# A decoder layer on one core: the first norm's transposes inside other products, the first expert product in a new order, the last norm's rows spread by TensorE

## The chip, the cores and the metric

The kernel runs on one core of one Trainium2 chip. The metric is the device time of one execution in microseconds (us); lower is better. Engines: PE is TensorE (PEld its weight loads), DVE VectorE, ACT ScalarE, POOL GpSimd, SP the engine that here only issues transfers (DMA). SPq and ACTq are the DMA queues that SP and ACT issue on.

## What is computed

One layer, for 256 tokens of width 1024, all in float32:

```
x = layer_norm(alpha*x + mixer(x) @ w_out)          # 16 attention heads
x = layer_norm(alpha*x + cross_attention(x, mem))   # 4 heads, 256 memory tokens
x = layer_norm(alpha*x + moe(x))                    # 32 experts, each token uses its top 4

h = xb @ w_gate_up[e] + b_gate_up[e];  g, u = h[:, :1024], h[:, 1024:]
g = min(g, 7);  u = clip(u, -7, 7)
y = ((u + 1) * g * sigmoid(1.702*g)) @ w_down[e] + b_down[e]
```

Each expert has 8 MB of gate/up weights and 4 MB of down weights. All 32 experts are computed, each for up to 64 tokens, so 384 MB of expert weights are read once.

## The kernel before

The program is written engine by engine; each engine works off its own list in order and waits on semaphores. Nothing is scheduled automatically.

**Front part.** The weights of mixer, memory attention and their output projections come in groups of 512 columns (2 MB) into six ring slots. `MIXER` and `CROSS` are tables that set the order of TensorE's products. The mixer's output projection is `wo0`, `wo1` (two column halves, each for token tile 0 and 1), and `cv1` tile 0, a product of the memory, follows it. Then the first norm's result (`x1`, in `reg_v`) is transposed, 16 transposes of 128x128 (`x1T`, four banks), and copied with gain and bias into `reg_bc` by ACT (channels 0 to 511, `xT_copy`) and DVE (the rest). The next product, `cq0`, reads `reg_bc`. POOL later applies gain and bias to `x1` itself.

**Router.** After the cross attention's output projection (`co0`, `co1`) DVE adds the residual and takes statistics; PE transposes the residual (`rT`), a router product in four parts follows (`rpart`, `router`), then DVE's logits, top 4 (`mask`), rank of each token within its expert (`rank`, a product on PE) and `places` (a 0/1 matrix `S`). PE gathers each expert's tokens with `S` from `x2`, the second norm's result (`gain2`, `scale_and_bias2` make its tile 1).

**Experts.** An expert is six chunks of 2 MB: four of gate/up (two rows of 128 channels each, so k = 0..7) and two of down. `ORDER` names nine slots of 2 MB (ring and three areas that the front part no longer needs). A chunk is loaded by SP as soon as the chunk before it in its slot has been used; SP issues in order. In the first expert pair the order is `OPENING`; the first row (k = 0) of expert 0 lies in a lent area (`reg_k`, 1 MB), so that half of its slot takes half of a later chunk early. `opened` counts the first products of expert 0, by which halves of slots come free; `chunks_used` and `gu_done` count later ones. `biases` adds the experts' gate/up bias by one product per bank before the weights' products.

**End.** The last pair (`final_pair`) gets its last down chunk in pieces; DVE, ACT and POOL then norm the sum, for which the third norm's gain and bias lie in `x_nat` on all 128 partitions, read by two transfers of 512 KB each that repeat the row for each partition.

Of the kernel before, what the change touches and what calls it, by code (L numbers as in the profile page):

```python
# [8 lines left out]
P = 128  # L9
D = 1024  # L10
T = 256
TT = T // P
KD = D // P
# [161 lines left out]
def hybrid_layer(nc, x, mem, w_in, b_forget, w_mix_out, rel_bias, ln1_g, ln1_b, w_cq, w_ck, w_cv, w_co,  # L175
# [9 lines left out]
    with ctx:  # L185
# [162 lines left out]
        lent_in, ahead_in, ahead2_in, opened = sem("lent_in"), sem("ahead_in"), sem("ahead2_in"), sem("opened")  # L348
# [12 lines left out]
        tile_done, further_done = sem("tile_done"), sem("further_done")  # L361
        nmr3_ready, xhat3_ready = sem("nmr3_ready"), sem("xhat3_ready")
# [72 lines left out]
        def _(sp):  # L435
# [79 lines left out]
            wait_opening(1)  # L515
            load_half(NSLOT + 1, 1, slot_in[1])
            for n in range(NSLOT + 2, OPEN * 2 * CH):
                wait_opening(n - NSLOT)
                load_chunk(*OPENING[n], n)
# [41 lines left out]
        def _(pool):  # L561
# [47 lines left out]
            pool.wait_ge(ln_in[2], 32)  # L609
# [10 lines left out]
        def _(act):  # L620
# [91 lines left out]
            def xT_copy(tag, i, tt):  # L712
# [3 lines left out]
                for k in range(4):  # L716
# [6 lines left out]
            std(0, 0)  # L723
            std(0, 1)
            act.wait_ge(nmr1_ready, 1)
            nc.scalar.activation(x1[:, 1, HALF:D], x1[:, 1, HALF:D], ACT.Identity, scale=rstd[:, 0, 1, 1:2],
                                 bias=nmr[:, 1:2]).then_inc(xhat_act, 1)
            evac_projection("cv1", 0)
            xT_copy("x1T", 0, 0)
            xT_copy("x1T", 0, 1)  # L730
# [33 lines left out]
            copy(("rT", 1, 0), rT[:, 0:4, :], four(("rT", 1, 0)))  # L764
            std(1, 1)
# [33 lines left out]
            load_ln(2, ln3_g, ln3_b)  # L799
# [15 lines left out]
            pair(NE // 2 - 1, last=True)  # L815
            act.wait_ge(tables_ready, 1)
# [21 lines left out]
        def _(dve):  # L838
# [115 lines left out]
            def residual(i, src, dst, groups, tag):  # L954
# [14 lines left out]
                dve.wait_ge(lncol_in, 64)  # L969
                for tt in range(TT):  # L970

# [9 lines left out]
            wait_filled(dve, ("o", NH // 2 - 1))  # L981
            residual(0, x_nat, x1, ("wo0", "wo1"), "x1T")
# [38 lines left out]
            def rT_copy(tt):  # L1021
                name = ("rT", tt, 1)
                copy(name, rT[:, 4:8, :], B(name)[:, :].rearrange("p (k t) -> p k t", k=4))
# [39 lines left out]
            rT_copy(0)  # L1063
# [31 lines left out]
            rT_copy(1)  # L1095
            scaled(1)
            rpart_copy(1)
# [11 lines left out]
            dve.wait_ge(ln_in[1], 32)  # L1109
            gain2(0)  # L1110
            logits(1)
# [141 lines left out]
            dve.wait_ge(ln_in[2], 32)  # L1253
# [11 lines left out]
        def _(pe):  # L1265
# [42 lines left out]
            def tokens_out(g, tt, src, arrived=None, between={}):  # L1308
# [12 lines left out]
                fill(last, name)  # L1321

# [60 lines left out]
            for what, *item in MIXER:  # L1383
                if what == "p":
# [5 lines left out]
                    elif g[:2] == "ck":  # L1390
# [50 lines left out]
            def transpose_normed(tag, src, i):  # L1441
                for tt in range(TT):
                    for half in range(2):
# [427 lines left out]
```

## Time and profile before

| | |
|---|---|
| time, median of 3 runs | 1207.15 us (1206.78 to 1207.22) |
| time of the profiled execution | 1207.5 us |
| its span, first to last instruction | 1205.6 us, so 1.9 us lie around it |
| busy: PE, DVE, ACT, POOL | 1148.1, 221.0, 132.7, 49.7 us |
| moved by DMA | 446.63 MB, mean 370 GB/s |
| share of the chain that ended last | PE 61%, DMA 35% |

Matmuls show as two records each, and their ends are modelled. A time in brackets is the engine's idle time just before and what ended it. PEclk is the granted clock of TensorE as a share of full speed (1.00 is 2.4 GHz, 0.50 is 1.2 GHz). A DMA issue names how many, how much and the median time from issue to landing.

### The profile page before, as it was taken

How to read it: one execution, taken by the hardware profiler on the slowest of the kernel's cores; microseconds unless marked ns; L12 is line 12 of the kernel's file. 1: busy time of each engine (PE TensorE's matmuls, PEld its weight loads, DVE VectorE, ACT ScalarE, POOL GpSimd, SP SyncE). 2: the span in 40 equal slices, each digit the busy share in tenths (PEclk: the TensorE clock that was granted, in tenths of full speed). 3: DMA queues.
4: the chain of work that ended last, by engine and by line, in shares of the span. 5: the costliest groups of instructions: out<-in, count | busy, mean ns of one | idle time of the engine just before them, and what ended most of it. 6: DMA issues, size and time to landing. Idle time of an engine off the chain costs nothing.

```text
span 1205.6 us, 12958 instructions
## 1 busy us (share of the span) xinstructions
PE 1148.1 (95%) x5354; PEld 521.5 (43%) x5354; DVE 221.0 (18%) x560; ACT 132.7 (11%) x280; POOL 49.7 (4%) x56
## 2 busy tenths in 40 slices
PE   9999999999999999999999999898989899999986
PEld 7686746754434343433333443333333333333322
DVE  1233112224211111121111111111111111111114
ACT  2133102221100000001000000000000000000001
POOL 0232003010000000000000000000000000000001
PEclk9999999999999999999999999999999999999998
DMA  9953333397999999999999999999999999999995
GB/s 351 315 209 140 138 120 132 134 354 301 430 426 428 427 427 425 429 430 427 427 430 427 427 427 429 428 429 428 428 428 429 428 428 429 429 428 428 429 427 210
DMA packets 55411, 446.63 MB, mean 370 GB/s; under 512 B 10273, under 2 KB 11441, under 8 KB 30161
## 3 DMA queue, kind: packets, MB, share of 16 engines
q1 hardware_dynamic: 52912, 439.96, 87.9%
q10 hardware_dynamic: 2464, 6.18, 1.4%
q8 instruction: 26, 0.43, 0.1%
q14 instruction: 9, 0.07, 0.0%
HBM read 445.06 MB, written 1.07 MB: 370 GB/s over the span
## 4 chain that ended last, share of the span: by engine, by line
PE 61%; DMA 35%; DVE 2%; issue 1%; ACT 0%; SPq 0%
DMA ring<-in_w_gate_up 32%; PE bank L1673 22%; PE bank L1317 9%; PE bank L1698 9%; PE bank L1304 8%; DMA ring<-in_w_down 3%; PE bank L1557 3%; PE bank L1618 2%; PE bank L1633 1%; PE bank L1338 1%; PE bank L1744 1%; PE bank L1687 1%; PE bank L1502 1%; PE bank L1480 1%; DMA ring<-in_w_in 1%
## 5 line engine op out<-in xcount | busy, mean ns | idle before, releaser
L1673 PE MATMUL bank<-ring,PT 128*64 128x512 f32 x1848 | 409.2, 594 | 30.2 <-DMA ring<-in_w_gate_up 30.2
L1673 PEld LDWEIGHTS bank<-ring,PT 128*64 128x64 f32 x1848 | 129.7, 137 | 303.6 <-issue 242.4
L1166 DVE TENSOR_SCALAR reg_k<-bank 128x512 f32<-128x512 f32 x32 | 22.1, 692 | 455.0 <-PE bank L1673 455.0
L1304 PE MATMUL bank<-reg_bc,ring 128*128 128x256 f32 x448 | 99.7, 381 | 1.8 <-ACT reg_bc L717 1.8
L786 ACT ACTIVATE reg_v<-reg_k 128x512 f32<-128x512 f32 x30 | 18.9, 630 | 690.7 <-DVE reg_k L1166 690.7
L1698 PE MATMUL bank<-reg_q,NCt 128*64 128x512 f32 x400 | 92.5, 605 | 0.0
L1304 PEld LDWEIGHTS bank<-reg_bc,ring 128*128 128x128 f32 x448 | 84.2, 190 | 15.8 <-issue 4.8
L1698 PE MATMUL bank<-reg_bc,NCt 128*64 128x512 f32 x400 | 90.1, 592 | 0.0
L1557 PEld LDWEIGHTS bank<-L,reg_a 128*128 128x128 f32 x512 | 62.9, 196 | 24.8 <-issue 23.5
L1557 PE MATMUL bank<-L,reg_a 128*128 128x128 f32 x512 | 69.3, 288 | 1.0 <-DVE L L1080 0.7
L1197 DVE COPY reg_v<-bank 128x512 f32<-128x512 f32 x28 | 19.4, 692 | 269.0 <-PE bank L1698 269.0
L1618 PE MATMUL bank<-reg_v,reg_k 64*128 64x512 f32 x256 | 63.6, 615 | 0.1
L1317 PE MATMUL bank<-ring,reg_bc 128*128 128x512 f32 x128 | 56.1, 594 | 0.0
L1698 PEld LDWEIGHTS bank<-reg_q,NCt 128*64 128x64 f32 x400 | 26.8, 138 | 63.2 <-issue 53.3
L1698 PEld LDWEIGHTS bank<-reg_bc,NCt 128*64 128x64 f32 x400 | 28.7, 137 | 57.1 <-issue 57.1
L612 POOL TENSOR_TENSOR reg_a<-reg_a,x_nat 128x512 f32<-128x512 f32 x1 | 1.3, 1262 | 916.9 <-ACT reg_a L830 916.9
L1633 PE MATMUL bank<-L 64*128 64x512 f32 x128 | 36.6, 650 | 0.0
L1317 PEld LDWEIGHTS bank<-ring,reg_bc 128*128 128x128 f32 x128 | 24.1, 190 | 29.0 <-issue 28.9
L1698 PE MATMUL bank<-ring,NCt 128*64 128x512 f32 x160 | 35.4, 595 | 0.0
L1618 PEld LDWEIGHTS bank<-reg_v,reg_k 64*128 64x128 f32 x256 | 21.9, 186 | 31.0 <-issue 28.4
L1317 PE MATMUL bank<-ring,reg_k 128*128 128x512 f32 x64 | 28.7, 597 | 0.0
L1687 PE MATMUL bank<-K,reg_k 128*128 128x128 f32 x128 | 22.2, 296 | 6.0 <-DVE reg_k L1174 6.0
(230 smaller groups left out, 693.1 us busy)
## 6 DMA issues: line engine op xcount, KB each, us to landing
ring<-in_w_gate_up SPq DMA_DIRECT2D x115, 2048.0 KB, 23.6
reg_bc<-in_w_down SPq DMA_DIRECT2D x26, 2048.0 KB, 20.7
reg_q<-in_w_down SPq DMA_DIRECT2D x25, 2048.0 KB, 19.2
ring<-in_w_down SPq DMA_DIRECT2D x9, 2048.0 KB, 19.0
ring<-in_w_in SPq DMA_DIRECT2D x5, 2048.0 KB, 17.7
reg_kv<-in_w_gate_up SPq DMA_DIRECT2D x5, 2048.0 KB, 18.5
reg_q<-in_w_gate_up SPq DMA_DIRECT2D x4, 2048.0 KB, 14.8
ring<-in_w_down SPq DMA_DIRECT2D x7, 1024.0 KB, 7.8
```

The lines of the kernel that those rows point to most:

```text
L786: nc.scalar.activation(sig, gbuf, ACT.Sigmoid, scale=SW_ALPHA).then_inc(sig_ready, 1)
L1166: nc.vector.tensor_scalar(gbuf, banks[0][:, :], LIMIT, None, ALU.min).then_inc(g_ready, 1)
L1197: nc.vector.tensor_copy(ysb[:, i, :], xy_ps[:, :]).then_inc(y_sb, 1)
L1304: last = mm(B(name)[:, a * T:(a + 1) * T], w[:, k, c:c + P], src[:, k, :], start=(k == 0), stop=(k == KD - 1))
L1317: last = mm(B(name)[:, :], src[:, k, tt * P:(tt + 1) * P], w[:, k, :], start=(k == 0), stop=(k == KD - 1))
L1338: last = mm(B(("qf", j))[:, a * T:(a + 1) * T], group_tile("qf")[:, k, c:c + P], reg_b[:, k, :], start=(k == 0 and a == 0), stop=(k == KD ...
L1557: last = mm((xy_ps, tr_ps)[half][:, j * P:(j + 1) * P], x2[:, tt, d:d + GUJ * (P - 1) + 1:GUJ], S[:, tt, :], start=(tt == 0 and j == 0), s ...
L1618: last = mm(acc[tt][half][:, :], SgT[rows, i, tt * P:(tt + 1) * P], ysb[rows, i, :], start=opens, stop=False, skip_group_check=True)
L1633: mm(ps[:, :], bsel[rows, i, :], bgu[rows, :], start=True, stop=False, skip_group_check=True)
L1673: last = mm(ps[half * CAP:(half + 1) * CAP, :], xgT[:, k, i * CAP:(i + 1) * CAP], w[:, j, col:col + HALF], start=False, stop=(k == KD - 1) ...
L1687: last = nc.tensor.transpose(tr_ps[:, j * P:(j + 1) * P], ubuf[:, j:j + DNJ * (P - 1) + 1:DNJ], ident)
L1698: last = mm(xy_ps[half * CAP:(half + 1) * CAP, :], hT[:, a:a + CAP], w[:, j, half * HALF:(half + 1) * HALF], start=(k == 0), stop=(k == KD ...
```

## The change

Five things change.

1. The 16 transposes of the first norm stand inside other products: tile 0's after the sixth of eight products of `wo0` tile 1, tile 1's after the fifth of `cv1` tile 0. ACT and DVE copy each tile's result at once.
2. The second residual transpose of tile 1 (`rT`) is copied by ACT, no longer by DVE, and DVE does `gain2(0)` before `rpart_copy(1)` and `scaled(1)`.
3. The first gate/up product of expert 0 runs over k = 1, 2, 3, 0, 4, 5, 6, 7 (it was 1, 0, 2, 3, ...); its bias products stand in it before k = 6 (they stood before the rank of tile 1). One rank product stands ahead of the wait for the mask.
4. SP loads one more chunk in halves, each as its half of a slot comes free: four counts of `opened` where there were two.
5. The third norm's gain and bias are read as one row of 4 KB each, and in the last pair PE spreads them over the partitions (a product of a row of ones with the row, two for each of gain and bias), and ACT copies the result into `x_nat`.

```diff
             load_half(NSLOT + 1, 0, ahead2_in)
-            wait_opening(1)
+            sp.wait_ge(opened, 3)
             load_half(NSLOT + 1, 1, slot_in[1])
-            for n in range(NSLOT + 2, OPEN * 2 * CH):
+            sp.wait_ge(opened, 4)
+            load_half(NSLOT + 2, 0, ahead3_in)
+            wait_opening(2)
+            load_half(NSLOT + 2, 1, slot_in[2])
+            for n in range(NSLOT + 3, OPEN * 2 * CH):
...
             std(0, 0)
+            xT_copy("x1T", 0, 0)
...
                                  bias=nmr[:, 1:2]).then_inc(xhat_act, 1)
+            xT_copy("x1T", 0, 1)
             evac_projection("cv1", 0)
-            xT_copy("x1T", 0, 0)
-            xT_copy("x1T", 0, 1)
...
             copy(("rT", 1, 0), rT[:, 0:4, :], four(("rT", 1, 0)))
+            copy(("rT", 1, 1), rT[:, 4:8, :], four(("rT", 1, 1)))
...
-            load_ln(2, ln3_g, ln3_b)
+            act.dma_start(x_nat[0:1, 0, :], ln3_g).then_inc(ln_in[2], 16)
+            act.dma_start(x_nat[0:1, 1, :], ln3_b).then_inc(ln_in[2], 16)
...
             pair(NE // 2 - 1, last=True)
+            for r in range(2):
+                act.wait_ge(ln3_rows, r + 1)
+                for half, ps in enumerate((gate_ps, up_ps)):
+                    nc.scalar.activation(x_nat[:, r, half * HALF:(half + 1) * HALF], ps[:, :], ACT.Copy).then_inc(ln3_spread, 1)
...
                                                 ALU.subtract, ALU.mult).then_inc(xhat_ready, 1)
-                dve.wait_ge(lncol_in, 64)
-                for tt in range(TT):
                     name = (tag, tt, 1)
...
             residual_half(1, x1, x1, ("co0", 1), 1, 0)
-            rT_copy(0)
+            rT_copy()
...
             variance(1, 1)
-            rT_copy(1)
-            scaled(1)
-            rpart_copy(1)
...
             dve.wait_ge(ln_in[1], 32)
+            dve.wait_ge(var_ready, TT + 2)
             gain2(0)
+            rpart_copy(1)
+            scaled(1)
             logits(1)
...
-            dve.wait_ge(ln_in[2], 32)
+            dve.wait_ge(ln3_spread, 4)
             gain3(0, 0)
...
+            def transpose_normed(tt):
+                for half in range(2):
+                    name = ("x1T", tt, half)
+                    wait_bank(pe, name)
+                    if (tt, half) == (1, 1):
+                        pe.wait_ge(xhat_act, 1)
+                    else:
+                        pe.wait_ge(xhat_ready, tt * 2 + half + 1)
+                    for j in range(4):
+                        k = 4 * half + j
+                        last = nc.tensor.transpose(B(name)[:, j * P:(j + 1) * P], x1[:, tt, k * P:(k + 1) * P], ident)
+                    fill(last, name)
...
+                    elif (g, j) == ("cv1", 0):
+                        tokens_out(g, j, memT, between={4: [lambda: transpose_normed(1)]})
...
+                    elif (g, j) == ("wo0", 1):
+                        tokens_out(g, j, oT, between={5: [lambda: transpose_normed(0)]})
...
+            def rank_of_first_tile():
+                wait_bank(pe, ("rank", 1))
+                mm(B(("rank", 1))[:, 0:NE], one, M[:, 0, :], start=True, stop=False)
...
-                wait_bank(pe, name)
-                if tt == 1:
-                    mm(B(name)[:, 0:NE], one, M[:, 0, :], start=True, stop=False)
+                if tt == 0:
+                    wait_bank(pe, name)
...
-            def biases(n, i, banks=(gate_ps, up_ps)):
+            def biases(n, i, banks=(gate_ps, up_ps), opens=True):
...
-                    mm(ps[:, :], bsel[rows, i, :], bgu[rows, :], start=True, stop=False, skip_group_check=True)
+                    mm(ps[:, :], bsel[rows, i, :], bgu[rows, :], start=opens, stop=False, skip_group_check=True)
...
-                opening = stage == "open" and type(p) is int and p == 0
-                for n, k in enumerate([1, 0] + list(range(2, KD)) if opening and i == 0 else range(KD)):
+                for k in range(KD):
...
-                    if n % GUJ == 0:
+                    if j == 0:
...
-                    if opening and (i, k) == (0, 0):
-                        pe.wait_ge(lent_in, 16)
-                        w = lent
...
-                    if opening and (i, n) in ((0, 0), (0, 2)):
-                        last.then_inc(opened, 1)
-                    elif n % GUJ == GUJ - 1 and k < KD - 1:
+                    if j == GUJ - 1 and k < KD - 1:
...
+                last.then_inc(gu_done, 1)
+            def first_gate_up():
+                pe.wait_ge(xgTa_sb, 1)
+                for n, k in enumerate((1, 2, 3, 0, 4, 5, 6, 7)):
+                    if k == 4:
+                        pe.wait_ge(xgTb_sb, 1)
+                    c, j = k // GUJ, k % GUJ
+                    if k == 0:
+                        pe.wait_ge(lent_in, 16)
+                        w = lent
+                    else:
+                        w = chunk(0, 0, c, "open")
+                    if k == 6:
+                        pe.wait_ge(bgu_in, 64)
+                        biases(0, 0, opens=False)
+                    for ps, c0 in zip((gate_ps, up_ps), (0, F)):
+                        for half in range(2):
+                            col = c0 + half * HALF
+                            last = mm(ps[half * CAP:(half + 1) * CAP, :], xgT[:, k, 0:CAP],
+                                      w[:, j, col:col + HALF], start=(n == 0), stop=(k == KD - 1), skip_group_check=True)
+                    if k in (1, 2, 3, 4):
+                        last.then_inc(opened, 1)
+                    elif k == 0:
+                        last.then_inc(chunks_used, 2)
+                    elif k == 5:
+                        last.then_inc(chunks_used, 1)
...
-                gate_up(0, 0, "open")
+                first_gate_up()
                 biases(1, 1, acc[0])
...
+            def spread_ln3(r):
+                if r == 0:
+                    pe.wait_ge(ln_in[2], 32)
+                    pe.wait_ge(gu_read, NE)
+                else:
+                    pe.wait_ge(ln3_spread, 2)
+                for half, ps in enumerate((gate_ps, up_ps)):
+                    last = mm(ps[:, :], one[0:1, :], x_nat[0:1, r, half * HALF:(half + 1) * HALF], start=True, stop=True)
+                last.then_inc(ln3_rows, 1)
...
+                def second_result():
+                    transpose_h(p * 2 + 2)
+                    spread_ln3(0)
...
-                final_down(p, 0, xy_ps, hT, lambda: transpose_h(p * 2 + 2))
+                final_down(p, 0, xy_ps, hT, second_result)
+                spread_ln3(1)
...
             wait_evacuated(pe, ("rpart", 0))
-            pe.wait_ge(bgu_in, 64)
-            biases(0, 0)
+            rank_of_first_tile()
             rank(1)
```

PE around the first norm, before. L1317 is a product of tokens (`wo0`, `wo1` from `reg_q`, `cv1` from `reg_bc`), L1452 the transposes, L1304 `cq0`:

```order
L1317 MATMUL bank<-ring,reg_bc 128x512 x16
L1317 MATMUL bank<-ring,reg_q 128x512 x32
L1317 MATMUL bank<-ring,reg_bc 128x512 x8
L1452 MATMUL bank<-K,reg_v 128x128 x16
L1304 MATMUL bank<-reg_bc,ring 128x256 x32
```

and of the change (L1327, L1343, L1314 are the same three):

```order
L1327 MATMUL bank<-ring,reg_bc 128x512 x16
L1327 MATMUL bank<-ring,reg_q 128x512 x22
L1343 MATMUL bank<-K,reg_v 128x128 x8
L1327 MATMUL bank<-ring,reg_q 128x512 x10
L1327 MATMUL bank<-ring,reg_bc 128x512 x5
L1343 MATMUL bank<-K,reg_v 128x128 x8
L1327 MATMUL bank<-ring,reg_bc 128x512 x3
L1314 MATMUL bank<-reg_bc,ring 128x256 x32
```

The sixteen transposes that stood between `cv1` and `cq0` now stand as two groups of eight, inside `wo0` tile 1 and inside `cv1` tile 0.

PE from the gather of the first tokens to the second expert's product, before. L1557 is the gather, L1633 the biases, L1547 and L1549 the rank, L1673 gate/up:

```order
L1557 MATMUL bank<-L,reg_a 128x128 x4
L1633 MATMUL bank<-L 128x512 x2
L1547 MATMUL bank<-M,K 128x32
L1549 MATMUL bank<-M,K 128x32
L1557 MATMUL bank<-L,reg_a 128x128 x8
L1673 MATMUL bank<-ring,PT 64x512 x4
L1673 MATMUL bank<-reg_k,PT 64x512 x4
L1673 MATMUL bank<-ring,PT 64x512 x24
L1633 MATMUL bank<-L 128x512 x2
L1673 MATMUL bank<-reg_q,PT 64x512 x8
```

and of the change (L1571 gather, L1647 biases, L1556 and L1563 rank, L1712 first product, L1685 later ones):

```order
L1571 MATMUL bank<-L,reg_a 128x128 x4
L1556 MATMUL bank<-M,K 128x32
L1563 MATMUL bank<-M,K 128x32
L1571 MATMUL bank<-L,reg_a 128x128 x8
L1712 MATMUL bank<-ring,PT 64x512 x12
L1712 MATMUL bank<-reg_k,PT 64x512 x4
L1712 MATMUL bank<-ring,PT 64x512 x8
L1647 MATMUL bank<-L 128x512 x2
L1712 MATMUL bank<-ring,PT 64x512 x8
L1647 MATMUL bank<-L 128x512 x2
L1685 MATMUL bank<-reg_q,PT 64x512 x8
```

The biases of expert 0 left the place before the rank and stand before the last eight products (k = 6, 7) of the first product; the lent row comes fourth.

PE in the last pair from the first expert's down product on, before (L1744 down, L1687 transposes of the second expert's result, L1618 the sum over tokens):

```order
L1673 MATMUL bank<-reg_q,PT 64x512 x8
L1744 MATMUL bank<-reg_bc,NCt 64x512 x8
L1687 MATMUL bank<-K,reg_k 128x128 x4
L1744 MATMUL bank<-ring,NCt 64x512 x8
L1744 MATMUL bank<-ring,PT 64x512 x4
L1618 MATMUL bank<-reg_v,reg_k 128x512 x2
```

and of the change (L1782, L1725, L1632 are the same; L1797 spreads a row):

```order
L1685 MATMUL bank<-reg_q,PT 64x512 x8
L1782 MATMUL bank<-reg_bc,NCt 64x512 x8
L1725 MATMUL bank<-K,reg_k 128x128 x4
L1797 MATMUL bank<-x_nat,K 128x512 x2
L1782 MATMUL bank<-ring,NCt 64x512 x8
L1797 MATMUL bank<-x_nat,K 128x512 x2
L1782 MATMUL bank<-ring,PT 64x512 x4
L1632 MATMUL bank<-reg_v,reg_k 128x512 x2
```

Two pairs of products of one row with 512 columns are new, one behind the transposes and one behind the rest of that down product.

## Rows read from the trace of the kernel before

**Rows 1.** Busy by stretch: its us; PE, PEld, DVE, ACT, POOL; PEclk; DMA share; GB/s.
```profile
280.00:285.00 5.00, 3.79 (x24) 2.83 (x25) 4.56 (x17) 2.71 (x6) 0.95 (x1) 1.00 1.04 442
286.00:288.00 2.00, 2.00 (x14) 1.18 (x14) 1.14 (x9) 0.68 (x2) 0.00 (x0) 1.00 0.13 41
310.00:1170.00 860.00, 822.75 (x3955) 317.79 (x3953) 131.27 (x309) 62.66 (x106) 0.00 (x0) 1.00 1.01 428
```

**Rows 2.** The chain that ended last: start us, us, what; two of its steps.
```profile
281.88 1.06 PE bank L1633 x4
...
1143.17 37.66 DMA ring<-in_w_down
```

**Rows 3.** Instructions in order of time, in the tail, 1179 to 1182 us.
```profile
1179.63 0.75 PE L1687 MATMUL bank<-K,reg_k 128*128 128x128 f32 x4
1180.42 0.60 ACT L795 ACTIVATE PT<-bank 128x512 f32<-128x512 f32 x1 [4.31 <-PE bank L1687]
...
1180.88 1.51 PE L1744 MATMUL bank<-ring,NCt 128*64 128x512 f32 x6 [0.49 <-DMA ring<-in_w_down]
```

**Rows 4.** Instructions in order of time, around the first norm, 184.7 to 195.6 us.
```profile
184.79 7.03 PE L1317 MATMUL bank<-ring,reg_bc 128*128 128x512 f32 x16
...
187.53 0.81 ACT L726 ACTIVATE reg_v<-reg_v,nmr,rstd 128x512 f32<-128x512 f32 x1 [0.55 <-DVE nmr L963]
...
191.65 1.91 PE L1452 MATMUL bank<-K,reg_v 128*128 128x128 f32 x16
...
195.38 0.45 PE L1304 MATMUL bank<-reg_bc,ring 128*128 128x256 f32 x1 [1.82 <-ACT reg_bc L717]
```

**Rows 5.** Instructions in order of time, before the first expert product and in it.
```profile
280.03 0.29 DVE L848 COPY PT<-bank 128x128 f32<-128x128 f32 x1
...
280.24 0.74 DVE L1100 SCALAR_TENSOR_TENSOR reg_a<-reg_v,mv,x_nat 128x512 f32<-128x512 f32 x1
...
283.53 0.19 DVE L1054 TENSOR_TENSOR RK<-bank,M 128x32 f32<-128x32 f32 x1 [0.19 <-PE bank L1549]
...
284.24 1.21 PE L1557 MATMUL bank<-L,reg_a 128*128 128x128 f32 x8 [0.74 <-DVE L L1080]
...
286.82 1.94 PE L1673 MATMUL bank<-ring,PT 128*64 128x512 f32 x8
288.59 1.89 PE L1673 MATMUL bank<-reg_k,PT 128*64 128x512 f32 x8
```

**Rows 6.** The queue of SP in order of time: when loads are issued.
```profile
288.80 5.48 SPq L474 DMA_DIRECT2D ring<-in_w_down  x3
...
300.82 0.33 SPq L468 DMA_DIRECT2D ring<-in_w_gate_up  x1
...
335.78 0.33 SPq L468 DMA_DIRECT2D ring<-in_w_gate_up  x1
```

**Rows 7.** Loads issued at 267.29, 277.20, 288.80, 309.63, 324.20, 335.78: KB, us to landing.
```profile
ring<-in_w_gate_up SPq DMA_DIRECT2D x1, 2048.0 KB, 7.6
...
reg_k<-in_w_gate_up SPq DMA_DIRECT2D x1, 1024.0 KB, 5.0
...
ring<-in_w_down SPq DMA_DIRECT2D x1, 1024.0 KB, 7.5
x_nat<-in_ln_b ACTq DMA_DIRECT2D x1, 512.0 KB, 9.2
...
reg_bc<-in_w_gate_up SPq DMA_DIRECT2D x1, 2048.0 KB, 12.3
...
ring<-in_w_gate_up SPq DMA_DIRECT2D x1, 2048.0 KB, 17.3
...
ring<-in_w_gate_up SPq DMA_DIRECT2D x1, 2048.0 KB, 10.6
```

**Rows 8.** Busy time by stretch, around 636 us, columns as in the first group.
```profile
636.00:637.00 1.00, 0.54 (x5) 0.54 (x6) 0.96 (x10) 0.00 (x0) 0.00 (x0) 1.00 1.00 426
638.00:642.00 4.00, 4.00 (x12) 0.91 (x10) 0.00 (x0) 0.24 (x1) 0.00 (x0) 0.57 0.98 418
```

More of the change, by code:

```diff
@@ L347, in hybrid_layer @@
         slot_in = [sem(f"slot_in{n}") for n in range(NSLOT)]
-        lent_in, ahead_in, ahead2_in, opened = sem("lent_in"), sem("ahead_in"), sem("ahead2_in"), sem("opened")
+        lent_in, ahead_in, ahead2_in = sem("lent_in"), sem("ahead_in"), sem("ahead2_in")
+        ahead3_in, opened = sem("ahead3_in"), sem("opened")
         piece_in = [sem(f"piece_in{j}") for j in range(len(PIECES))]
@@ L361, in hybrid_layer @@
         tile_done, further_done = sem("tile_done"), sem("further_done")
+        ln3_rows, ln3_spread = sem("ln3_rows"), sem("ln3_spread")
         nmr3_ready, xhat3_ready = sem("nmr3_ready"), sem("xhat3_ready")
@@ L607, in _ @@
             nc.gpsimd.memset(bdn, 0.0).then_inc(moe_zeroed, 1)
-            pool.wait_ge(ln_in[2], 32)
+            pool.wait_ge(ln3_spread, 4)
             pool.wait_ge(xhat3_ready, 1)
@@ L981, in _ @@
             wait_filled(dve, ("o", NH // 2 - 1))
+            dve.wait_ge(lncol_in, 64)
             residual(0, x_nat, x1, ("wo0", "wo1"), "x1T")
@@ L1019, in scaled, with rT_copy @@
                                                op0=ALU.mult, op1=ALU.add).then_inc(nmr_ready, 1)
-            def rT_copy(tt):
-                name = ("rT", tt, 1)
+            def rT_copy():
+                name = ("rT", 0, 1)
                 copy(name, rT[:, 4:8, :], B(name)[:, :].rearrange("p (k t) -> p k t", k=4))
@@ L1439, in _ @@
                                 skip_group_check=True), ("qk", h))
-            def transpose_normed(tag, src, i):
-                for tt in range(TT):
-                    for half in range(2):
-                        name = (tag, tt, half)
-                        wait_bank(pe, name)
-                        if (tt, half) == (1, 1):
-                            pe.wait_ge(xhat_act, 1)
-                        else:
-                            pe.wait_ge(xhat_ready, tt * 2 + half + 1)
-                        for j in range(4):
-                            k = 4 * half + j
-                            last = nc.tensor.transpose(B(name)[:, j * P:(j + 1) * P], src[:, tt, k * P:(k + 1) * P], ident)
-                        fill(last, name)
             def normed_arrived(tag):
@@ L1460, in normed_arrived @@
                 return arrived
-            transpose_normed("x1T", x1, 0)
             for what, *item in CROSS:
@@ L1541, in router @@
                 fill(mm(B(name)[:, 0:NE], rsb[:, tt, :], K[:, C_STK:C_STK + NE], start=True, stop=True), name)
+            def rank_of_first_tile():
+                wait_bank(pe, ("rank", 1))
+                mm(B(("rank", 1))[:, 0:NE], one, M[:, 0, :], start=True, stop=False)
             def rank(tt):
                 name = ("rank", tt)
-                wait_bank(pe, name)
-                if tt == 1:
-                    mm(B(name)[:, 0:NE], one, M[:, 0, :], start=True, stop=False)
+                if tt == 0:
+                    wait_bank(pe, name)
                 pe.wait_ge(mask_ready, tt + 1)
@@ L1643, in chunk @@
                         pe.wait_ge(ahead2_in, 16)
+                    elif n == NSLOT + 2:
+                        pe.wait_ge(ahead3_in, 16)
                 elif stage == "loop":
@@ L1848, in _ @@
                 gather(0)
+                pe.wait_ge(ln3_spread, 4)
                 biases(NE, 0)
```

## The prediction

> **What bounds the kernel now.** I read four views, in this order: busy time by stretch, the chain that ended last, the instructions in order of time at three places, and the queue of SP with the landing times. By stretch, the DMA engines are busy from 310 to 1170 us with a share of 1.01 at 428 GB/s, while between 286 and 288 they are nearly empty (0.13) [rows 1]. So from about 290 us on the end is set by how early the stream of expert weights gets going and how many bytes it still has, even where PE never rests. The chain agrees: its last step before the tail is a load of down weights that was issued at 1143.17 and landed 37.66 us later, at 1180.83 [rows 2]. PE had finished the transposes at 1180.38 and waited 0.49 us for it [rows 3]; from there on PE, then DVE, run to the end. So the time is the moment at which that load lands plus a tail bound by PE. Every edit has to be read as a shift of one or the other.
>
> What starts the stream? The loads from 288.80 on are each released by a part of the first product, which starts at 286.82 [rows 5, 6]. PE's own path sets that start: products up to `cv1`, the transposes, `cq0` and so on.
>
> **First edit, the first norm's transposes.** Before, the 16 transposes follow `cv1`, and `cq0` starts at 195.38 after 1.82 us of idle PE, waiting for ACT's copies [rows 4]. The transposes cost PE the same wherever they stand, so what can go is 1.82. Is the input there in time? `cv1`'s eight products take 7.03, so 0.88 each; the fifth ends 4.4 us after its start. The last of the normed values was ready at 187.53 + 0.81 = 188.34, 3.55 us after the start of `cv1` at 184.79 [rows 4]. It waits 0.85 us less, so nothing. The copies for which PE waited 1.82 us were those of both tiles; only tile 1's are left, with the three products behind the transposes (2.6 us) to cover them. Gain 1.8, at most 1.82, at least 0 if the copies are still waited for.
>
> **Second and third edits, up to the first product.** DVE ran `rpart_copy` at 280.03, `gain2(0)` at 280.24, and was late for the gather, which idled 0.74 us [rows 5]. `rpart_copy` waits for PE, which first finishes a gather, so a faster copy of the transpose wins nothing. Now `gain2(0)` (0.74) fills that wait, but `scaled(1)` comes behind `rpart_copy`; the two orders are about equal. With the biases (1.06, at 281.88) [rows 2] gone and one rank product ahead of the mask, the rank no longer makes DVE wait the 0.19 us at 283.53 [rows 5]. I take 0.1; the ends are 0 and 0.3. So the first product starts 1.8 + 0.1 = 1.9 us earlier, at 284.9.
>
> The biases cost nothing before, since PE waited for DVE anyway. In the first product nothing covers them: 1.06 us on PE. From k = 6 on PE is therefore only 1.9 - 1.06 = 0.84 us earlier than before.
>
> **Fourth and fifth edits, the stream.** One k of the product takes 288.59 - 286.82 = 1.77 us [rows 5]. A load alone needs 5.0 us for 1 MB and 7.6 for 2 MB; a queued one lands 2.45 us per MB behind the one before it (1.049 MB at 428 GB/s) [rows 1, 7]. Before, the first half was issued at 288.80 and took 7.5, not 5.0, because the third norm's two rows, repeated for 128 partitions (2 x 512 KB), came in between; the second of them took 9.2 us [rows 7]. Now these are 8 KB. The halves are released after products 1, 2, 3, 5 and 6, the next full chunk at the end of the product. Issues: 286.9, 288.7, 290.4, 294.0, 295.7, then 300.82 - 0.84 = 299.98 [rows 6]. Landings: 291.9, 294.35, 296.8, 299.25, 301.7, then max(301.7 + 4.9, 299.98 + 7.6) = 307.6, then 4.9 each: 312.5, 317.4. The last of these is the load that was issued at 309.63 and landed at 321.9 [rows 7]. So the stream is 4.5 us ahead.
>
> It does not keep all of it. The load issued at 324.20 landed at 341.5, and the next was issued only at 335.78, when PE freed its slot; it landed at 346.4 after 10.6 us [rows 6, 7]. A lone load takes 7.6, so here the stream has 3.0 us in hand, not more. With PE 0.84 earlier: issue 334.94, landing no earlier than 342.5; the queue would have allowed 341.5 - 4.5 + 4.9 = 341.9. The gain is 346.4 - 342.5 = 3.9 us. Behind it the stream runs at full share to the end, so the load that ends the chain also lands 3.9 earlier. The ends: 4.5 if the lone price there is under 7.0, and 2.0 with no gain in the first two edits.
>
> The Trainium skill, "DMA: Bandwidth & Descriptors", section "Anatomy of one DMA", fits about 2.0 us plus bytes at 436 GB/s, so 6.8 us for 2 MB, on another issuing path than the one used here. By that the stream would keep all 4.5 us and the sum below would be 0.6 lower; the row's 7.6 goes first.
>
> **The tail.** A spread is two products with 512 columns. That each has one row instead of 128 is no known saving here, so I price it by `cv1`'s products: 2 x 0.88 = 1.77 us [rows 4]. The first pair stands behind the transposes that end at 1180.38, where only 0.49 us of waiting covers it [rows 3]: +1.28. The second stands behind the rest of the first down product, where PE waits for nothing: +1.77. Its own wait, for ACT's two copies of 0.60 each [rows 3], lies beside four k of the down product and costs nothing; without that cover it would be up to 1.2. Behind it stand the second down product and the sums, so it all lands on the end: 3.05 us. Lower end: if the two products of a pair ran side by side, as the two of the biases do (1.06 for both) [rows 2], 0.57 + 1.06 = 1.6. Upper end, with the copies uncovered: 4.2.
>
> **Sum.** -3.9 + 3.05 = -0.85 us on the profiled 1207.5, so 1206.65. The median of the runs shown is 0.35 lower, hence 1206.3.
>
> **A fall of TensorE's clock** is what speaks most against this. At 636 us, in a stretch where PE was busy 0.54 with small products, the clock was still 1.00, and right behind it, from 638 to 642, the granted clock was 0.57 on average (near the level of 1.2 GHz, then back to 2.4): 4 x 0.43 = 1.7 us lost [rows 8]. Between 280 and 285 PE was busy 3.79 of 5 us, with the biases in it, and kept 1.00 [rows 1]; without them it is about 2.7 of 5. The Trainium skill, "TensorE: Matmul & The Clock Gate", Part 1, says that the clock follows how busy PE has just been; the row at 638 agrees. By that rule the first product may run slow, by the rows of 280 to 285 not; I give the fall one chance in four or so.
>
> **Rivals.**
> - Clock falls once at the first product: 1.7 us on PE, so PE is 0.86 later than before at 335.78, the stream keeps 10.6 - 7.6 - 0.86 = 2.1, and the sum is -2.1 + 3.05 = +0.95: 1208.1. Chance 0.25.
> - Slower: the same clock stays low long enough to cost 3.4 us (twice what rows 8 show). PE is 2.56 later at 335.78, the stream keeps 0.45, the sum is +2.6: 1209.75. It decides from a loss of 3.2 us on. For it: the thin stretch now has two waits in a row. Against: the run before shows only falls that cost 1.7. Chance 0.09.
> - Faster: the spread's pairs run side by side (1.6 in place of 3.05) and the stream keeps 4.5, for both of which a row stands at one end: -2.9, so 1204.25. Against: both products of a pair use the same row. Chance 0.16.
> - The transposes' gain doesn't come (PE waits in `cv1` as long as it waited behind it): PE is 0.96 later at 335.78, the stream keeps 2.0, +1.05: 1208.2. Against: 0.85 us in hand. Chance 0.04.
>
> **How the numbers follow.** My forecast has 0.46, and its own range is 1205.3 to 1207.5. Less than 0.2% (2.4 us: below 1204.74 or above 1209.56) can hardly be told from no change. Faster is the third rival, 0.16; slower the second, 0.09; the forecast and the two others are within, 0.75. A range from 1204.0 to 1209.0 leaves out the slower rival and some of the faster one, under 0.2.
>
> **What would show it.** `cq0` starts near 193.6 without an idle time before it; the first product near 284.9, with PEclk 1.00; the load that took 7.5 us takes near 5.0; the load issued near 335 takes near 7.6 us; DMA share stays at 1.01 behind it; the last down load lands near 1177; PE then shows two pairs of 1.77 us, and the time from that landing to the end is 3 us longer than before (24.8). I am wrong if the spread products hide or cost less, if the clock falls, or if PE waits anywhere between 195 and 335 where it did not.

## The result, and the profile after

The changed kernel is slower: 1211.33 us in the median of 11 runs (1208.91 to 1212.50), the kernel before 1207.22 on the same chip (1206.75 to 1208.47, 11 runs). The ratio is 1.0032 (95% interval 1.0024 to 1.0041), so +3.9 us (2.9 to 4.9) where -0.85 was forecast. The profiled execution took 1210.61 us, 0.7 below the median; its span is 1208.7, so +3.1 on the one of before, and all traces below are read against that +3.1. I go through it in the prediction's order.

**The first norm** went as forecast. The chain of the changed kernel around `cq0` (compare [rows 4]):

```profile
190.04 0.87 PE bank L1343 x8
190.92 2.58 PE bank L1327 x6
193.50 13.81 PE bank L1314 x64
```

The transposes (L1343), the last three products of `cv1` (L1327) and `cq0` (L1314) follow each other without a wait; `cq0` starts 1.88 us earlier.

**Before the first expert product** the clock fell. The changed kernel by stretch, columns as in [rows 1]:

```profile
280.00:282.00 2.00, 0.45 (x3) 0.34 (x3) 1.93 (x7) 1.65 (x3) 0.00 (x0) 1.00 1.03 442
282.00:284.00 2.00, 2.00 (x10) 1.98 (x11) 1.90 (x9) 0.28 (x1) 0.00 (x0) 0.61 0.97 418
284.00:286.00 2.00, 2.00 (x9) 1.49 (x10) 0.91 (x8) 0.79 (x2) 0.00 (x0) 0.54 0.03 8
```

Its instructions in order of time (compare [rows 5]):

```profile
280.75 0.41 PE L1563 MATMUL bank<-M,K 128*128 128x32 f32 x2 [0.85 <-DVE M L1057]
...
281.96 3.53 PE L1571 MATMUL bank<-L,reg_a 128*128 128x128 f32 x16 [0.80 <-DVE L L1090]
...
285.42 2.56 PE L1712 MATMUL bank<-ring,PT 128*64 128x512 f32 x10
```

The stretch without the biases kept PE busy for 0.45 of 2 us (two waits for DVE, 0.85 and 0.80), and from 282 to 286 the granted clock was 0.61 and 0.54, close to the level of 1.2 GHz. The eight gather products (16 records) took 3.53 us; the same line takes 2.08 for 16 records at full clock (in the tail's chain below). The gathers start 2.28 us earlier than before (281.96 against 284.24 in [rows 5]), which is more than the forecast 1.9; 0.88 of that is lost in them, and the first product starts at 285.42, 1.40 us earlier than before.

The first product in the chain that ended last, before:

```profile
286.89 13.88 PE bank L1673 x64
```

and in the change, with the biases (L1647) in it:

```profile
285.49 10.64 PE bank L1712 x48
296.13 1.06 PE bank L1647 x4
297.19 3.58 PE bank L1712 x16
```

**The stream.** SP's queue of the changed kernel in order of time (compare [rows 6]):

```profile
287.59 8.91 SPq L476 DMA_DIRECT2D ring<-in_w_down  x5
300.81 0.33 SPq L470 DMA_DIRECT2D ring<-in_w_gate_up  x1
```

Three loads of the changed kernel, issued at 296.17, 300.81 and 335.78 (KB, us to landing; compare [rows 7]):

```profile
ring<-in_w_down SPq DMA_DIRECT2D x1, 1024.0 KB, 7.7
ring<-in_w_gate_up SPq DMA_DIRECT2D x1, 2048.0 KB, 10.6
ring<-in_w_gate_up SPq DMA_DIRECT2D x1, 2048.0 KB, 9.8
```

The full load behind the first product is issued at 300.81, as before (300.82 in [rows 6]), and lands at 311.4. The one of 335.78 lands at 345.6, only 0.8 us earlier than before. The changed kernel by stretch from there:

```profile
302.00:306.00 4.00, 4.00 (x22) 1.35 (x20) 2.25 (x8) 0.17 (x1) 0.00 (x0) 1.00 0.95 322
306.00:310.00 4.00, 4.00 (x21) 1.47 (x20) 0.00 (x0) 0.60 (x1) 0.00 (x0) 1.00 0.99 377
```

The DMA engines count as busy (0.95, 0.99) but move 322 and 377 GB/s, not the 428 of [rows 1]. Before, with the same two loads issued at the same moments (300.82 and 305.46), the same stretches were

```profile
302.00:306.00 4.00, 4.00 (x22) 1.35 (x20) 2.25 (x8) 0.18 (x1) 0.00 (x0) 1.00 1.03 438
306.00:310.00 4.00, 4.00 (x21) 1.48 (x20) 0.00 (x0) 0.60 (x1) 0.00 (x0) 1.00 0.99 422
```

What differs is the load ahead: before, that was one of 2 MB which landed at 306.6; in the change it is a half which landed at 303.9.

**The tail**, from the chain that ended last (compare [rows 2, 3]):

```profile
1128.78 2.08 PE bank L1571 x16
...
1139.44 36.18 DMA reg_bc<-in_w_down
1175.76 3.65 PE bank L1782 x16
...
1180.10 1.91 PE bank L1797 x4
1182.01 3.58 PE bank L1782 x16
1185.59 1.91 PE bank L1797 x4
1187.50 1.87 PE bank L1782 x8
```

L1797 is the spread, L1782 the down products. Before, the second half of the first down product began at 1180.88; now it begins at 1182.01, and behind the second spread pair the end is 3.1 us later than before. Of the stream's lead 0.3 us is left here. The last full down load, in SP's queue,

```profile
1142.88 0.33 SPq L470 DMA_DIRECT2D ring<-in_w_down  x1
```

is issued 0.29 us earlier than in [rows 2] and takes 37.7 us again. In between the lead over the kernel before wanders: 1.0 us at most (the load that lands at 660) and, just before the end, -0.6 at one load (1151); what makes it wander is open.

### The profile page after: what moved, and what is told of

It reads as the page before. It is cut to its first block, busy times and chain, and to the rows that moved or that the text cites. A ratio compares the mean times of both kernels' runs of the same rounds, so it can differ in the third digit from the quotient of the medians.

```text
span 1208.7 us, 12981 instructions
## 1 busy us (share of the span) xinstructions
PE 1152.6 (95%) x5362; PEld 523.9 (43%) x5362; DVE 219.5 (18%) x559; ACT 135.7 (11%) x285; POOL 49.7 (4%) x56
## 4 chain that ended last, share of the span: by engine, by line
PE 62%; DMA 35%; DVE 2%; issue 1%; SPq 0%; ACT 0%; DVEq 0%
DMA ring<-in_w_gate_up 31%; PE bank L1685 21%; PE bank L1327 9%; PE bank L1736 9%; PE bank L1314 8%; PE bank L1571 3%; DMA reg_bc<-in_w_down 3%; PE bank L1632 2%; PE bank L1647 1%; PE bank L1782 1%; PE bank L1712 1%; PE bank L1361 1%; PE bank L1725 1%; PE bank L1513 1%; PE bank L1491 1%
## 5 line engine op out<-in xcount | busy, mean ns | idle before, releaser
L1685 PE MATMUL bank<-ring,PT 128*64 128x512 f32 x1792 | 396.5, 594 | 31.0 <-DMA ring<-in_w_gate_up 31.0
L1685 PEld LDWEIGHTS bank<-ring,PT 128*64 128x64 f32 x1792 | 126.0, 137 | 296.3 <-issue 235.8
L1314 PE MATMUL bank<-reg_bc,ring 128*128 128x256 f32 x448 | 99.6, 381 | 0.0
L1314 PEld LDWEIGHTS bank<-reg_bc,ring 128*128 128x128 f32 x448 | 84.3, 190 | 14.3 <-issue 3.2
L1571 PEld LDWEIGHTS bank<-L,reg_a 128*128 128x128 f32 x512 | 64.1, 199 | 24.4 <-issue 23.5
L1571 PE MATMUL bank<-L,reg_a 128*128 128x128 f32 x512 | 70.4, 291 | 0.8 <-DVE L L1090 0.8
L1632 PE MATMUL bank<-reg_v,reg_k 64*128 64x512 f32 x256 | 63.6, 615 | 0.1
L1327 PE MATMUL bank<-ring,reg_bc 128*128 128x512 f32 x128 | 56.3, 594 | 0.0
L1647 PE MATMUL bank<-L 64*128 64x512 f32 x128 | 37.1, 656 | 0.0
L1327 PEld LDWEIGHTS bank<-ring,reg_bc 128*128 128x128 f32 x128 | 24.0, 190 | 28.5 <-issue 28.4
L1632 PEld LDWEIGHTS bank<-reg_v,reg_k 64*128 64x128 f32 x256 | 21.9, 186 | 31.0 <-issue 28.4
L1327 PE MATMUL bank<-ring,reg_k 128*128 128x512 f32 x64 | 28.7, 597 | 0.0
L1725 PE MATMUL bank<-K,reg_k 128*128 128x128 f32 x128 | 22.2, 296 | 6.0 <-DVE reg_k L1184 6.0
```

Source lines behind the costliest of these rows:

```text
L1314: last = mm(B(name)[:, a * T:(a + 1) * T], w[:, k, c:c + P], src[:, k, :], start=(k == 0), stop=(k == KD - 1))
L1327: last = mm(B(name)[:, :], src[:, k, tt * P:(tt + 1) * P], w[:, k, :], start=(k == 0), stop=(k == KD - 1))
L1571: last = mm((xy_ps, tr_ps)[half][:, j * P:(j + 1) * P], x2[:, tt, d:d + GUJ * (P - 1) + 1:GUJ], S[:, tt, :], start=(tt == 0 and j == 0), s ...
L1632: last = mm(acc[tt][half][:, :], SgT[rows, i, tt * P:(tt + 1) * P], ysb[rows, i, :], start=opens, stop=False, skip_group_check=True)
L1647: mm(ps[:, :], bsel[rows, i, :], bgu[rows, :], start=opens, stop=False, skip_group_check=True)
L1685: last = mm(ps[half * CAP:(half + 1) * CAP, :], xgT[:, k, i * CAP:(i + 1) * CAP], w[:, j, col:col + HALF], start=False, stop=(k == KD - 1) ...
```

## The experiments

Each ran in five rounds beside the kernel before, on three chips in all, so the ratios compare and the plain times less well. Differences in us are (ratio - 1) x 1207.3; the interval of each is about 1.1 us to either side, so that of a difference between two rows about 1.5.

| run | ratio (95%) | us against before |
|---|---|---|
| the change (first measurement) | 1.0032 (1.0024 to 1.0041) | +3.9 |
| `e1_again` | 1.0028 (1.0018 to 1.0038) | +3.4 |
| `e2_biases_ahead` | 1.0008 (0.9999 to 1.0017) | +1.0 |
| `e3_spread_earlier` | 1.0012 (1.0003 to 1.0021) | +1.4 |
| `e4_both_moved` | 0.9988 (0.9979 to 0.9997) | -1.4 |
| `e5_biases_k4` | 1.0024 (1.0015 to 1.0033) | +2.9 |
| `e6_spread_alone` | 1.0027 (1.0018 to 1.0036) | +3.3 |
| `e7_transposes_alone` | 0.9980 (0.9971 to 0.9989) | -2.4 |
| `e8_no_spread_old_biases` | 0.9981 (0.9972 to 0.9990) | -2.3 |
| `e9_biases_twice` | 1.0016 (1.0007 to 1.0025) | +1.9 |
| `e10_transposes_spread_moved` | 0.9985 (0.9976 to 0.9994) | -1.8 |

### The change again, and each of two suspects moved

The first run is the changed kernel as it is.

> The changed kernel once more, unchanged, for a second trace of it. Theory 1 (the spread adds some 3.3 us to the tail, and the stream of expert weights loses its lead between 300 and 310 us, because there only one load of 2 MB is outstanding): the load issued near 300.8 takes 10 us or more again, the stream is ahead by about 1 us at 340 and the time is near 1211.3. Rival (that slow load was an accident of one execution): it takes near 7.6 us here, the stream is ahead by some 3 us, and this execution takes some 2 us less than the first one.

The second puts the biases of expert 0 back ahead of the rank:

```diff
+            pe.wait_ge(bgu_in, 64)
+            biases(0, 0)
             rank_of_first_tile()
             rank(1)
...
-                    if k == 6:
-                        pe.wait_ge(bgu_in, 64)
-                        biases(0, 0, opens=False)
```

> The changed kernel with expert 0's bias products back ahead of the rank. Theory 1: the clock stays at 1.00 before the first product, which starts near 284.9 and ends near 298.8; the next full chunk is issued 2 us earlier than in the changed kernel, no load then waits alone, the stream is ahead by 2 to 3 us at 340, and the time is near 1209. Rival (something behind 340 us takes back any lead of the stream): the time stays near 1211.3.

The third moves the spread pairs into the last gate/up product, into two other banks, and ACT's copies between the two experts of the last pair:

```diff
-                for half, ps in enumerate((gate_ps, up_ps)):
+                for half, ps in enumerate((xy_ps, tr_ps)):
...
-                gate_up(p, 1, "final")
+                def first_row():
+                    pe.wait_ge(sgT_sb, p + 1)
+                    pe.wait_ge(hT_sb, p * 2 + 1)
+                    spread_ln3(0)
+                gate_up(p, 1, "final", behind={0: first_row, 2: lambda: spread_ln3(1)})
+                pe.wait_ge(ln3_spread, 4)
```

> The changed kernel with the four spread products inside the last gate/up product (behind k = 1 and k = 5), where PE waits for weights, through two banks that are free there. Theory 1: PE's idle time of 1.25 + 1.34 + 0.49 us in that stretch takes up nearly all of the 3.8 us, so the tail is 2.5 to 3 us shorter than in the changed kernel: near 1208.5. Rival (the tail is not what costs): 1211.3.

The fourth does both.

> Both of these: bias products back ahead of the rank, spread inside the last gate/up product. Theory 1: the two gains add up, near 1206, which is below the kernel before (1207.2). Rival of e2: near 1208.5.

`e1_again` repeats the change: again the clock falls near 282 us, again the load behind the first product takes 10.5 us. The medians of `e2`, `e3` and `e4` are 1208.6, 1208.9 and 1205.5 us; theory 1 had said 1209, 1208.5 and 1206. The biases' place costs 2.4 to 2.9 us (`e2` against `e1` and the change; `e4` against `e3`: 2.8), the spread's place 2.0 to 2.5 (`e3` against `e1` and the change; `e4` against `e2`: 2.4). Each of these differences alone is not far outside its interval; that the pairs agree carries the reading. Both together turn the loss into a gain. `e4_both_moved` by stretch, before the first product and behind it:

```profile
280.00:282.00 2.00, 1.49 (x8) 0.62 (x6) 1.85 (x7) 1.77 (x4) 0.00 (x0) 1.00 1.03 442
282.00:284.00 2.00, 1.53 (x10) 1.34 (x11) 1.93 (x9) 0.53 (x1) 0.00 (x0) 1.00 0.97 418
302.00:306.00 4.00, 4.00 (x22) 1.44 (x20) 0.28 (x2) 0.60 (x1) 0.00 (x0) 1.00 1.04 444
306.00:310.00 4.00, 4.00 (x22) 1.51 (x20) 0.00 (x0) 0.60 (x1) 0.00 (x0) 1.00 0.99 418
```

Its load behind the first product, issued at 298.81 (KB, us to landing):

```profile
ring<-in_w_gate_up SPq DMA_DIRECT2D x1, 2048.0 KB, 9.0
```

With the biases in it PE is busy for 1.49 of 2 us and the clock stays at 1.00. All twelve profiled executions agree: in the four without the biases there (the change, `e1`, `e3`, `e5`) the clock falls between 281 and 284 us, in the eight with them it doesn't. The load is issued 2.0 us earlier than in the change and lands 3.6 us earlier, at 307.8; the DMA engines move 444 and 418 GB/s. Its chain that ended last, in the tail:

```profile
1155.55 1.06 PE bank L1648 x4
1156.61 3.58 PE bank L1686 x16
1160.19 1.91 PE bank L1794 x4
1162.10 7.02 PE bank L1686 x32
1169.12 1.91 PE bank L1794 x4
1171.03 3.58 PE bank L1686 x16
1174.61 3.43 PE bank L1780 x16
...
1178.73 5.30 PE bank L1780 x24
```

From 1155.55 on the chain is PE alone, with the two pairs (L1794, 1.91 each) in it. The last full down load lands at 1177.5 and waits for PE until 1178.73. The moved spread (3.8 us) fills the waits that PE had for its last loads (0.69, 1.33 and 0.48 us in `e7` below, which has no spread), and the rest, 1.2 us from 1177.5 to 1178.73, is paid.

### The biases earlier in the first product

```diff
-                    if k == 6:
+                    if k == 4:
```

> The changed kernel with the biases of expert 0 inside the first product ahead of k = 4 instead of k = 6, so PE does the same work and the first full load is issued at the same time (300.8 us), but the time between the last half load's issue and it falls from 4.64 to about 3.6 us. Theory A (what slows that load is the queue of SP running nearly dry behind the last half): the load takes 9.0 us as in the runs where that time was 3.43, lands near 309.8, the load issued near 335.8 takes about 9.0, and the end comes 1 to 1.6 us before the changed kernel's: 1209.3 to 1209.9. Theory B (the load is slow for another reason, the place of the biases in the queue's order does not matter): it takes 10 to 10.6 us again, and the time is that of the changed kernel, 1210.4 to 1211.3. Both: the clock still falls near 282 us.

The time and the load (10.4) speak for theory B and against A as I had put it. But its loads show more. The third half, the fourth (the first behind the biases) and the full load, issued at 290.7, 295.3 and 300.5 (KB, us to landing):

```profile
ring<-in_w_down SPq DMA_DIRECT2D x1, 1024.0 KB, 7.4
ring<-in_w_down SPq DMA_DIRECT2D x1, 1024.0 KB, 7.5
ring<-in_w_gate_up SPq DMA_DIRECT2D x1, 2048.0 KB, 10.4
```

The third half lands at 298.1, the fourth at 302.85: 4.8 us for 1 MB, where in `e4` the same two (7.7 and 6.8 us, issued 3.43 apart) landed 2.5 apart. The full load then lands at 310.9, 0.7 later than 4.9 behind the last half (305.3). So most of the loss moved with the biases; it did not go away.

### The biases in both places

The change, with the biases also ahead of the rank; the first product throws that first result away.

```diff
+            pe.wait_ge(bgu_in, 64)
+            biases(0, 0)
             rank_of_first_tile()
             rank(1)
```

> The changed kernel with the biases of expert 0 computed twice: ahead of the rank, where they stood before (their result is thrown away by the first product), and again inside the first product. The stretch ahead of the gathers is then as busy as before, and the product as long as in the changed kernel. The run with the biases only ahead was 2.0 to 2.7 us faster than the changed kernel. Theory A (both halves of the edit cost: the clock's fall about 0.9 us and the longer product 1.06 us): granted clock 1.00 from 282 to 286, first product at 284.6 to 284.9, full load issued near 299.9 to 300.1 and taking 10 us or more, time 1209.5 to 1210. Theory B (the fall of the clock is all of it): 1208.3 to 1208.9, the load taking 9.0. Theory C (the longer product is all of it, the clock does not matter): 1210.4 to 1211.3.

This run by stretch:

```profile
280.00:282.00 2.00, 1.64 (x9) 0.77 (x8) 1.81 (x7) 1.92 (x4) 0.00 (x0) 1.00 1.05 451
282.00:284.00 2.00, 1.39 (x9) 1.20 (x10) 1.95 (x8) 0.38 (x1) 0.00 (x0) 1.00 0.95 410
302.00:306.00 4.00, 4.00 (x22) 1.48 (x20) 1.60 (x6) 0.60 (x1) 0.00 (x0) 1.00 0.95 379
306.00:310.00 4.00, 4.00 (x20) 1.48 (x18) 0.00 (x0) 0.34 (x1) 0.00 (x0) 1.00 0.92 307
```

Its queue of SP, in order of time:

```profile
286.94 8.91 SPq L476 DMA_DIRECT2D ring<-in_w_down  x5
300.17 0.33 SPq L470 DMA_DIRECT2D ring<-in_w_gate_up  x1
```

The load of 300.17 (KB, us to landing):

```profile
ring<-in_w_gate_up SPq DMA_DIRECT2D x1, 2048.0 KB, 9.9
```

The clock stays at 1.00 and the loads start 0.65 us earlier than in the change. The hole behind the halves is there all the same: the load takes 9.9 us, and the DMA engines fall to 379 and 307 GB/s. Theory A comes nearest, with the first product at 285.0, the issue and the 9.9 us each about 0.1 outside what it said; the time lies between `e2` and the change, but the intervals are too wide to split the 2.4 to 2.9 us between clock and product.

### One edit alone

`e6` is the kernel before with the fifth edit only:

```diff
-            load_ln(2, ln3_g, ln3_b)
+            act.dma_start(x_nat[0:1, 0, :], ln3_g).then_inc(ln_in[2], 16)
+            act.dma_start(x_nat[0:1, 1, :], ln3_b).then_inc(ln_in[2], 16)
...
-                final_down(p, 0, xy_ps, hT, lambda: transpose_h(p * 2 + 2))
+                final_down(p, 0, xy_ps, hT, second_result)
+                spread_ln3(1)
```

> The kernel before with the fifth edit alone. Theory A (the tail of the changed kernel costs 3.1 to 3.4 us, the saved 1.05 MB come into the stream but only as far as a load with little behind it allows): the load issued at 335.8 lands near 344.8 instead of 346.4, so 1.6 us of the 2.4 reach it, the tail adds 3.2: +1.6, 1208.9. Theory B (nothing of the saved bytes reaches the end): +3.2, 1210.5. Theory C (all 2.4 us reach the end): +0.8, 1208.1.

`e7` is the kernel before with the first edit only:

```diff
+                    elif (g, j) == ("cv1", 0):
+                        tokens_out(g, j, memT, between={4: [lambda: transpose_normed(1)]})
...
+                    elif (g, j) == ("wo0", 1):
+                        tokens_out(g, j, oT, between={5: [lambda: transpose_normed(0)]})
...
-            transpose_normed("x1T", x1, 0)
```

> The kernel before with the first edit alone. Theory A (the 1.8 us of cq0's wait are a gain for the whole of PE up to the stream, and the clock falls only because the biases left): first product near 285.0 at a granted clock of 1.00, full load issued near 299.0, the whole stream 1.8 us earlier and the end too: 1205.5 with nothing lost, at least 0.9 of it: 1205.5 to 1206.4. Theory B (the earlier PE only waits longer for DVE before the gathers, or the clock falls there too): first product 286 or later, 1206.8 to 1207.5.

`e6` costs the whole tail, +3.3: next to nothing of the 1.05 MB that it saves reaches the end (theory B). Its load behind the first product, issued at 301.85 (KB, us to landing):

```profile
ring<-in_w_gate_up SPq DMA_DIRECT2D x1, 2048.0 KB, 10.9
```

This execution ran 1.03 us later from the start (301.85 against 300.82); the load takes 10.9 us against 10.7 before. Without the two repeated rows the first half takes 5.0 us instead of 7.5, but the three loads behind it (issued at 293.26, 294.98 and 298.41) land 0.3, 0.95 and 1.0 us later than the prediction's rule has it (the landing ahead plus 2.45 us per MB, or a lone load's price), and together that is nearly the 2.4 us that the bytes were worth. Once, the clock fell behind a spread pair too, 1183 to 1185 us at 0.55 (`e6` by stretch):

```profile
1183.00:1185.00 2.00, 2.00 (x7) 0.67 (x8) 0.00 (x0) 1.08 (x2) 0.00 (x0) 0.55 0.99 408
```

The 16 records of down product behind that pair took 5.28 us instead of the 3.58 in the change, so 1.7 us. This is the slowest of the eleven executions (1213.5 us, median 1211.4); whether the others had such a fall isn't recorded, so the +3.3 may hold some of it.

`e7` gains 2.4 (1.3 to 3.5): theory A. The load behind the first product is issued at 298.65 and lands at 310.7, the last full down load lands at 1179.6, 1.3 us earlier than in [rows 2]. From its chain that ended last:

```profile
1142.64 36.94 DMA ring<-in_w_down
```

### Without the spread, and the moved spread with the transposes alone

`e8` is `e2` without the fifth edit:

```diff
-            act.dma_start(x_nat[0:1, 0, :], ln3_g).then_inc(ln_in[2], 16)
-            act.dma_start(x_nat[0:1, 1, :], ln3_b).then_inc(ln_in[2], 16)
+            load_ln(2, ln3_g, ln3_b)
...
-                final_down(p, 0, xy_ps, hT, second_result)
-                spread_ln3(1)
+                final_down(p, 0, xy_ps, hT, lambda: transpose_h(p * 2 + 2))
```

`e10` is `e7` with the fifth edit as `e3` has it, so with the two diffs shown for these.

> The kernel with the biases back ahead of the rank and no spread at all: the third norm's rows are read repeated for 128 partitions as before. Theory A (with the spread moved into the last gate/up product it lies almost beside the stream, and the 1.05 MB it saves are worth about what it costs): 1205.3, within 0.6 of the version with both moved (1205.48). Theory B (the moved spread still costs PE its 3.8 us at the end): 1202 to 1203.5. Theory C (the repeated rows, back in the stream at 289 to 298, slow the halves and use up the lead): 1206.5 to 1207.3.

> The kernel before with the first edit and with the fifth in its moved form (spread products inside the last gate/up product), without edits 2 to 4. The version with all five, both parts moved, took 0.9988 of the kernel before, the first edit alone 0.9980. Theory A (edits 2 to 4 only bring something once the rows are small, because then the halves find an empty queue): slower than the version with all five, the load issued near 333.7 lands near 344.4, 1206 to 1207. Theory B (edits 2 to 4 bring nothing at all): as the first edit alone or as the version with all five, 1205 to 1205.8.

`e8` fits theory A. `e10` lands the load of 333.6 at 344.4, as theory A said, but its time, at A's edge, can't be told from B. Edits 2 to 4 without the biases' move, and with the repeated rows, are worth nothing measurable: `e8` equals `e7`. In `e8` the repeated rows are back between the halves, and the load issued at 298.71 takes 12.9 us; in `e10` the rows are small but the halves are as before, and that load (298.59) takes 11.7; only `e2` and `e4`, with both, have 9.0. Of `e4`'s lead only a part reaches the end, since PE bounds the tail there: its last full down load lands 2.1 us before that of `e7`, but PE starts on it only 0.9 us before (1178.73 against 1179.63). `e4`, `e7`, `e8` and `e10` overlap in their intervals; each beats the kernel before, and the first edit alone is the simplest of them.

## Why the prediction was wrong

**The step that failed** is the stream's: "Landings: 291.9, 294.35, 296.8, 299.25, 301.7, then max(301.7 + 4.9, 299.98 + 7.6) = 307.6", and with it the gain of 3.9. The load landed at 311.4, 3.8 us later. The prediction's own "queue would have allowed 341.5 - 4.5 + 4.9 = 341.9" becomes 345.7 with these 3.8, and the load of 335.78 landed at 345.6: there the queue set the landing, not PE or a lone load's price. The gain was 0.8 at that load and 0.3 at the end. With the tail's 3.4 that is the +3.1 of the profiled execution. That a lead at that load is carried on to the end was right: in `e4` it is 3.6 us there and 3.3 at the last full down load. Three things were wrong in the landings:

1. *The issue.* I had "PE is therefore only 1.9 - 1.06 = 0.84 us earlier". The biases' 1.06 was right (`296.13` to `297.19` in the chain). The 1.9 was 1.4, since the clock fell in the gathers; the product itself took 0.34 longer than before beside the biases (14.22 against 13.88 us), and 1.40 - 1.06 - 0.34 leaves nothing at 300.81. The biases, which I let "cost nothing" in their old place, kept the clock up there; `e9`, where it stays up, issues its loads 0.65 us earlier in an execution that ran 0.26 us later from `cq0` on, so 0.9 us for that, in line with the 0.88 lost in the gathers.
2. *The hole.* The rule of the sum, the landing ahead plus 4.9, needs a load to be still well under way when the next is issued. It holds in `e4`: the last half, issued at 295.38, landed at 302.9, and 302.9 + 4.9 = 307.8 is where the load landed. In the change the biases put 4.64 us between the two issues instead of 3.43; the last half lands at 303.9, so 308.8 was due, and it was 311.4: 2.6 more (`e9`: 302.95 + 4.9 against 310.05, 2.2 more; `e1` 2.7; `e3` 1.8; `e5`, where the hole lies earlier, 2.3 more at the fourth half: 4.8 against 2.5). So 1.06 us on PE cost the stream 1.8 to 2.7 us besides.

   The spacing of the issues is not quite the cause: in `e10` a 2 MB load issued 3.43 us behind the one ahead (295.16) also landed 1.65 us late, at 304.65. What these loads have in common is the time that the one ahead still had to its landing: 2.75 to 3.1 us. Loads issued with 3.3 to 3.7 us left were 0.5 to 1.3 late (the second half of the change, which the sum has at 294.35, landed 1.06 late that way); with under 2 us left (`e6`, `e10`) they came at a lone load's price to within 0.3, and with 4.0 or more, which `e2` and `e4` have, they were at most 0.9 late but for one (`e8`, 1.4). That is how the twelve traces lie, not an experiment on it. That the DMA engines count as busy meanwhile, at 300 to 380 GB/s, is measured; why their packets take longer there isn't.
3. *The bytes.* I had the first half take 5.0 instead of 7.5 (it took 5.1) and counted that as lead. `e6` shows that alone it is worth nothing; together with the earlier halves it is worth 3.8 us at the load behind the first product (`e4` against `e8`: 307.8 and 311.6).

**The tail** was sized nearly right: 3.05 forecast, 3.4 measured from the landing on (a pair takes 1.91, not 1.77). `e6` has it alone, +3.3, with that run's doubt about the clock. The two products of a pair did not run side by side.

**The transposes** were right: 1.82 forecast, 1.88 at `cq0`, and by themselves 2.4 (1.3 to 3.5) in time. The rival that this gain is absent is refuted.

**The clock** was named as what speaks most against the forecast, with the right reason (the thin stretch without the biases) and 1.7 us as its price; it fell at 282, mostly in the gathers instead of the product, and cost 0.9 at the loads. The Trainium skill, "TensorE: Matmul & The Clock Gate", Part 1, has the clock follow how busy PE has just been; the stretches with 0.45 and 1.49 of 2 us, and the clocks of 0.61 and 1.00 behind them, agree; the fall in `e6` at 1183 us, behind 6 us in which PE had no wait, doesn't follow from it. The slower rival, a long fall of the clock, wasn't what made it slower.

**The load's price.** The Trainium skill's "Anatomy of one DMA" in "DMA: Bandwidth & Descriptors" gives, by a fit for another issuing path, an estimate of 6.8 us for 2 MB; the shortest 2 MB load in these runs took 7.5 (`e6`, issued at 210.5; 7.6 in [rows 7]), and behind 300 us 9.0 at best, queued.

## What to carry to other kernels

Work that stands in a wait of its engine can be free twice: it takes no time there, and here it kept the clock up; moving it out cost its own 1.06 us, 0.9 for the clock, and a hole of 1.8 to 2.7 us in what that engine releases. Price a load queue by its issues as well as its bytes: in this opening, where the loads are released one by one, saved bytes were worth nothing by themselves (`e6`), and 3.8 us at one load where halves were also released earlier (`e4` against `e8`). Ask of each load how much is still under way when it is issued. And work added behind the last landing is paid in full, so an edit that saves bytes early by adding products there has to be measured by itself before it is bundled with a good one.

## What the runs showed of the hardware

- A product with one row in place of 128 (512 columns, float32) is no cheaper: a pair takes 1.91 us against 1.77 for two of `cv1`.
- A DMA share of 0.92 to 0.99 can go with 300 to 380 GB/s instead of 428, for about 8 us, behind a load that was issued when the one ahead had 2.8 to 3.1 us left to its landing (the change, `e9`).
- Behind a spread pair with one row, PE without a wait for 6 us, the granted clock fell to 0.55 once (`e6`, 1183 us); in the change the same pair left it at 1.00.
